# Hybrid decoder layer on one core: the z projection in three split passes, half-block weights, and statistics moved to ScalarE

**Profile.** How to read it: one execution, slowest core, us unless ns; L and a number is a source line. 1 busy time by engine, 2 the same in 40 slices (tenths; PEclk the granted TensorE clock), 3 DMA queues, 4 the chain that set the end, 5 groups by cost and what they waited for, 6 DMA issues and landing times. The chain is left out here.

```text
span 1731.6 us, 32559 instructions
## 1 busy us (share of the span) xinstructions
PE 1496.0 (86%) x13616; PEld 1179.0 (68%) x13617; DVE 926.9 (54%) x1076; ACT 624.5 (36%) x911; POOL 224.4 (13%) x177
## 2 busy tenths in 40 slices
PE   2699799979699999898999979944999999999960
PEld 1584444434399999776888868844888888888850
DVE  5446425375644444464332237845669557675817
ACT  1201022132122222342221123323768568685820
POOL 0006201010100000023100000000323223232310
PEclk9999899989899999999999989955999999999985
DMA  9544310200200000212111032335679777797625
GB/s 349 208 148 133 152 43 29 80 25 12 76 14 4 4 4 5 77 60 103 55 55 37 19 135 107 143 129 170 223 269 365 244 248 252 240 381 230 205 58 209
DMA packets 84302, 229.39 MB, mean 132 GB/s; under 512 B 5584, under 2 KB 16464, under 8 KB 81120
## 3 DMA queue, kind: packets, MB, share of 16 engines
q1 hardware_dynamic: 72672, 188.10, 29.7%
q0 software_dynamic: 7520, 27.33, 6.8%
q10 hardware_dynamic: 4000, 12.32, 2.0%
HBM read 194.18 MB, written 33.55 MB: 132 GB/s over the span
## 5 line engine op out<-in xcount | busy, mean ns | idle before, releaser
L560 PE MATMUL ps<-hT,ring 128*128 128x512 f32 x448 | 197.0, 599 | 10.3 <-PEq L131 10.3
L560 PEld LDWEIGHTS ps<-hT,ring 128*128 128x128 f32 x448 | 85.6, 192 | 120.4 <-issue 120.4
L1204 PE MATMUL ps<-hT_hi,g_hi 128*128 128x512 f32 x256 | 101.3, 396 | 0.5 <-DVE hT_lo L1164 0.5
L1204 PE MATMUL ps<-hT_lo,g_hi 128*128 128x512 f32 x256 | 99.6, 389 | 0.0
L1204 PE MATMUL ps<-hT_hi,g_lo 128*128 128x512 f32 x256 | 99.6, 389 | 0.0
L1754 DVE TENSOR_TENSOR wg_lo<-wg,wg_hi 128x2048 fp32r<-128x2048 f32 x32 | 73.5, 2301 | 8.7 <-DMA gate1b<-gate_scratch 4.4
L1714 ACT ACTIVATE xT<-ps,modc 128x128 f32<-128x128 f32 x208 | 75.6, 478 | 4.5 <-PE ps L1813 4.5
L1688 POOL DMA_INDIRECT acc_scratch<-yst,to x25 | 59.1, 2366 | 122.2 <-DVE yst L1780 122.2
L1754 DVE TENSOR_TENSOR wu_lo<-wu,wu_hi 128x2048 fp32r<-128x2048 f32 x32 | 71.7, 2283 | 0.6 <-ACT wu_hi L1725 0.6
L1754 DVE TENSOR_TENSOR wd_lo<-wd,wd_hi 128x2048 fp32r<-128x2048 f32 x32 | 71.8, 2285 | 0.0
L670 DVE TENSOR_TENSOR dz<-zraw 128x1024 f32<-128x1024 f32 x14 | 17.2, 1226 | 101.6 <-ACT zraw L604 101.5
(11 more groups left out here) (345 smaller groups left out, 3666.0 us busy)
## 6 DMA issues: line engine op xcount, KB each, us to landing
wg<-e_gate_dram SPq DMA_DIRECT2D x16, 2048.0 KB, 10.2
wu<-e_up_dram SPq DMA_DIRECT2D x16, 2048.0 KB, 10.5
wd<-e_down_dram SPq DMA_DIRECT2D x16, 2048.0 KB
mod_w<-w_mod_dram SPq DMA_DIRECT2D x24, 1024.0 KB, 5.3
ring<-w_in_dram SPq DMA_DIRECT2D x10, 1024.0 KB, 6.6
ring<-w_in_dram SPq DMA_DIRECT2D x16, 512.0 KB, 3.7
kt<-x_dram ACTq DMA_DIRECT2D x8, 512.0 KB, 6.3
ring<-w_out_dram SPq DMA_DIRECT2D x8, 512.0 KB, 5.9
```

Of the source, the lines that this page charges most:

```text
L560: ins = pe.matmul(bank(m % 4), ring[:, n // 2 % 3, n % 2, kc, :], hT[:, kc, h * 512:(h + 1) * 512], start=(kc == 0), stop=(kc == KC - 1))
L1204: ins = pe.matmul(bank(b + h), w[i][:, kc, :], x[o][:, kc, H[h]], start=(kc == 0 and m == 0), stop=(kc == chunks - 1 and m == 2))
```

**Old kernel.**

| | us |
|---|---|
| median of 3 executions | 1734.92 (1731.62 to 1738.68) |
| profiled execution, time | 1733.32 |
| profiled execution, span | 1731.6 |
| PE busy in the span | 1496.0 (86%) |
| DVE busy | 926.9 (54%) |
| ACT busy | 624.5 (36%) |
| mean HBM and DMA rate | 132 GB/s |

**Reference program.**

```python
def layer(x, c):
    mod = silu(c) @ w_mod + b_mod                       # 6 * 1024 columns
    shift1, scale1, gate1, shift2, scale2, gate2 = split(mod, 6)
    h = ln(x) * (1 + scale1) + shift1
    z = h @ w_in                                        # 38 blocks of 128 columns
    y_a = rwkv7_branch(z[:1792])                        # 14 blocks: token shift, decay, keys, delta-rule scan
    y_b = spatial_gating_branch(z[1792:2816])           # 8 blocks
    gate_a, gate_b = sigmoid(z[2816:3840]), sigmoid(z[3840:])   # 16 blocks
    mixed = (gate_a * (y_a @ w_branch_a) + gate_b * (y_b @ w_branch_b)) @ w_out
    x = layer_norm(ALPHA * x + (1 + gate1) * mixed)
    h = ln(x) * (1 + scale2) + shift2
    return layer_norm(ALPHA * x + (1 + gate2) * moe_ffn(h))     # top-2 of 16 experts

def rwkv7_branch(z):
    z = z + (prev_token(z) - z) * mu
    r, k, v, zw, za, zg = split(z)
    decay = exp(-exp(-softplus(-(w0 + tanh(zw) @ w2)) - 0.5))
    a, g = sigmoid(a0 + za @ a2), sigmoid(zg) @ g2
    kk = k * k_k / max(norm_of_head(k * k_k), 1e-12)
    k = k * (1 + (a - 1) * k_a)
    y = ln_of_head(wkv7_scan(r, decay, k, v, -kk, kk * a))
    return (y + sum_of_head(r * k * r_k) * v) * g
```

**Change tried.** In `prepare_recurrence` each float32 z product becomes three float32r products of split operands. ACT makes the upper parts of hT and of the weights, DVE subtracts to get the lower parts, and hT itself is given up after that. The weights come in half blocks of 256 KB through two buffers. The small projections run in two groups, ahead of the rounds. The upper part of hT goes to DRAM and comes back in `mix_branches`, in place of the split there; the lower part stays. Stores of g are issued by ACT and stores of the bonus by GpSimd. In the first phase x has four buffers, and half of the first modulation columns come from small matmuls, so that DVE accumulates 1024 columns of each row and no longer 2048. In `combine` the sums of x and of squares of tiles 1 to 7 are taken by ACT.

```diff
                     project_and_gate(tiles(s), env, yb_d, gate2_d)
-                    phase_ends(keep=["p_w_slot0", "p_w_slot1"])
+                    phase_ends(keep=["p_w_slot0", "p_w_slot1", "yb_out0", "yb_out1", "gate2_out"])
+                kept.close()
+                h_lo = tiles(through)("hT_lo", [P, KC, T], F32R, side="right")
...
@@ project_and_gate
-    xs, xn = kt[:, 0:2, :], kt[:, 2:4, :]
+    xs, xn = [kt[:, 0, :], kt[:, 1, :], at[:, 2, :], at[:, 3, :]], kt[:, 2:4, :]
...
+                if 3 <= n < KC + 3:
+                    sp.wait_ge(mod_cols, n - 2)
...
-            for i in range(2):
-                sp.wait_ge(yb_out[i], 32)
-            sp.wait_ge(gate2_out, 16)
...
+                w = mod_w[:, n % 3, :] if j else mod_w[:, n % 3, D:]
...
+            def columns_of_first(kc):
...
+                for c in range(KC):
+                    ins = pe.matmul(ps[:, 4, c:c + 1], mod_w[:, kc % 3, c * P:(c + 1) * P], cond[:, kc:kc + 1], start=(kc == 0 and c == 0), stop=(kc == KC - 1 and c == KC - 1))
...
-            mod_columns(0, 0, 4, 0)
-            mod_columns(0, D, 4, KC).then_inc(mod_mm, 1)
+            mod_columns(0, 0, 5, 0).then_inc(mod_mm, 1)
...
@@ prepare_recurrence, SyncE
+            for m in range(2, HALVES):
+                if m == 4:
+                    need(sp, h_hi=KC)
+                    sp.dma_start(hh_d, h_hi[:].bitcast(F32)).then_inc(hh_out, 16)
+                need(sp, w_hi=m - 1, w_lo=m - 1)
+                sp.dma_start(raw[m % 2], a["w_in"][m // 2][:, m % 2 * W:(m % 2 + 1) * W]).then_inc(w_slot[m % 2], 16)
...
@@ prepare_recurrence, TensorE
+                need(pe, z_evac=n - 1)
+                for m in (2 * n, 2 * n + 1):
+                    need(pe, w_hi=m + 1, w_lo=m + 1)
+                    for j in range(4):
+                        kc = 4 * (m % 2) + j
+                        if n == 0:
+                            need(pe, h_hi=kc + 1, h_lo=kc + 1)
+                        for h in range(2):
+                            for t, (w, x) in enumerate(((w_hi, h_hi), (w_lo, h_hi), (w_hi, h_lo))):
+                                ins = pe.matmul(bank(2 * (n % 2) + h), w[:, m % 2, j * P:(j + 1) * P], x[:, kc, H[h]],
+                                                start=(kc == 0 and t == 0), stop=(kc == KC - 1 and t == 2))
+                    ins.then_inc(S["p_z_half"], 1)
...
             z(2)
+            need(pe, thw=1, z_mixed=2, sg=1, lora_in=48)
+            lora_products(0)
+            lora_products(1)
+            z(3)
+            lora_products(2)
+            lora_products(3)
+            for p in range(NP):
+                if p:
+                    z(3 + 3 * p)
+                z(4 + 3 * p)
+                need(pe, sq=p + 1, lora_evac=3 * NP, bonus=p)
+                both(4, k["headones"], t1, "p_ss_mm")
+                if p + 1 < NP:
+                    z(5 + 3 * p)
+                need(pe, b1=p + 1, nrm=p + 1)
+                both(4, k["headones"], dz, "p_bs_mm")
...
@@ prepare_recurrence, ScalarE
+            def upper(*halves):
+                for m in halves:
+                    if m < HALVES:
+                        act.wait_ge(w_slot[m % 2], 16 * (m // 2 + 1))
+                        need(act, z_half=m - 1)
+                        act.copy(w_hi[:, m % 2, :], raw[m % 2]).then_inc(S["p_w_hi"], 1)
...
@@ prepare_recurrence, GpSimd
+                need(pool, bonus=p + 1)
+                pool.dma_start(bonus_d[p], bst[:]).then_inc(b_out, 16)
...
@@ prepare_recurrence, VectorE
+            def lower(*halves):
+                for m in halves:
+                    if m < HALVES:
+                        need(dve, w_hi=m + 1, z_half=m - 1)
+                        dve.tensor_tensor(w_lo[:, m % 2, :], raw[m % 2], w_hi[:, m % 2, :].bitcast(F32), ALU.subtract).then_inc(S["p_w_lo"], 1)
...
+                    mixed(2 + 3 * p)
+                    lower(8 + 6 * p)
+                    decay_sums(p)
+                    lower(9 + 6 * p)
+                    mixed(3 + 3 * p)
...
+                lower(10 + 6 * p, 11 + 6 * p)
...
+                link(dve.tensor_scalar(t1, t1, 1e-12, None, ALU.max))
+                lower(12 + 6 * p)
+                link(dve.reciprocal(t1, t1))
+                lower(13 + 6 * p)
...
@@ mix_branches
-            for kc in range(KC):
-                act.copy(h_hi[:, kc, :], hT[:, kc, :]).then_inc(S["h_hi"], 1)
...
+            for kc in range(KC):
+                pool.dma_start(h_hi[:, kc, :], hh_d[:, kc, :]).then_inc(hh_in[kc], 16)
...
-                dve.tensor_tensor(h_lo[:, kc, :], hT[:, kc, :], h_hi[:, kc, :].bitcast(F32), ALU.subtract).then_inc(S["h_lo"], 1)
...
@@ combine
+            def total(i):
...
+                act.activation(unused[:, 0, :], acc[:, i, :], ACT.Identity, accum_out=mv[:, i, 0:1]).then_inc(S["sum"], 1)
...
+            def squares(i):
...
+                act.activation(unused[:, 1, :], acc[:, i, :], ACT.Square, bias=mv[:, i, 0:1], accum_out=mv[:, i, 1:2]).then_inc(S["square"], 1)
```

More of the change, by code:

```diff
@@ L171, in build @@
             kept = through.enter_context(ExitStack())
-            hT = tiles(kept)("hT", [P, KC, T])
+            hT = tiles(kept)("hT", [P, KC, T], side="right")
             with ExitStack() as early:
@@ L193, in build @@
                 with ExitStack() as s:
-                    mix_branches(tiles(s), env, mix, mixed, h_lo, g_d, bonus_d, yb_d)
+                    mix_branches(tiles(s), env, mix, mixed, h_lo, hh_d, g_d, bonus_d, yb_d)
                     phase_ends()
@@ L225, in project_and_gate @@
     u, yb = at, bt[:, 0:2, :]
-    macc = [x.rearrange("p a t -> p (a t)") for x in (at[:, 2:4, :], kt[:, 0:2, :], bt[:, 2:4, :])]
+    macc = {j: x.rearrange("p a t -> p (a t)") for j, x in ((0, at[:, 1:2, :]), (1, kt[:, 0:2, :]), (2, bt[:, 2:4, :]))}
     stats = sb("stats", [P, NT, 2, 6])
@@ L238, in project_and_gate @@
     bsb = sb("bsb", [P, NP, P])
-    consts_in, x_in, x_norm, x_turned = sem("consts_in"), [sem("x_in0"), sem("x_in1")], sem("x_norm"), sem("x_turned")
+    consts_in, x_in, x_norm, x_turned = sem("consts_in"), [sem(f"x_in{i}") for i in range(4)], sem("x_norm"), sem("x_turned")
     x_stats, x_rstd, h_evac, h_ready = sem("x_stats"), sem("x_rstd"), sem("h_evac"), sem("h_ready")
@@ L286, in load_x @@
             def load_x(i):
[L287 to L292, removed]
+                if i >= 4:
+                    act.wait_ge(x_norm, i - 3)
+                act.dma_start(xs[i % 4], a["x"][i * P:(i + 1) * P, :]).then_inc(x_in[i % 4], 16)
+            for i in range(4):
+                load_x(i)
             act.wait_ge(consts_in, 48)
@@ L536, in _ @@
             sp.dma_start(lora[64:128, :], a["a2"]).then_inc(S["p_lora_in"], 16)
[L537 to L548, removed]
+            sp.dma_start(g2, a["g2"]).then_inc(S["p_lora_in"], 16)
+            for m in range(2, HALVES):
[4 more added lines that the diff above has]
+                sp.dma_start(raw[m % 2], a["w_in"][m // 2][:, m % 2 * W:(m % 2 + 1) * W]).then_inc(w_slot[m % 2], 16)
+            sp.wait_ge(hh_out, 16)
         @block.tensor
@@ L552, in z, with lora_products @@
             def z(n):
[L553 to L558, removed]
-                    for kc in range(KC):
-                        ins = pe.matmul(bank(m % 4), ring[:, n // 2 % 3, n % 2, kc, :], hT[:, kc, h * 512:(h + 1) * 512], start=(kc == 0), stop=(kc == KC - 1))
-                    ins.then_inc(S["p_z_mm"], 1)
+                need(pe, z_evac=n - 1)
[10 more added lines that the diff above has]
+                    ins.then_inc(S["p_z_half"], 1)
             def both(b, lhsT, rhs, done):
                 for h in range(2):
-                    ins = pe.matmul(bank(b + h), lhsT, rhs[:, h * 512:(h + 1) * 512], start=True, stop=True)
+                    ins = pe.matmul(bank(b + h), lhsT, rhs[:, H[h]], start=True, stop=True)
                 ins.then_inc(S[done], 1)
+            def lora_products(p):
+                for n, (w, x) in enumerate(((lora[0:64, :], wa[0:64, :]), (lora[64:128, :], wa[64:128, :]), (g2, sg[:]))):
+                    j = 3 * p + n
+                    need(pe, lora_evac=j - 1)
+                    both(4 + 2 * (j % 2), w[:, p * P:(p + 1) * P], x, "p_lora_mm")
             z(0)
@@ new lines, in _, with evac, lora_evac, exp_in @@
+        @block.scalar
+        def _(act):
+            def upper(*halves):
[4 more added lines that the diff above has]
+                        act.copy(w_hi[:, m % 2, :], raw[m % 2]).then_inc(S["p_w_hi"], 1)
+            def evac(n):
+                need(act, zero=1, z_mixed=n - 1, z_half=2 * n + 2)
+                act.copy(zraw[:, n % 2, 1:T + 1], banks(2 * (n % 2))).then_inc(S["p_z_evac"], 1)
+            def lora_evac(p):
+                for n in range(3):
+                    j = 3 * p + n
+                    need(act, lora_mm=j + 1)
+                    src = banks(4 + 2 * (j % 2))
+                    if n == 2:
+                        if p >= 2:
```

(150 more changed lines are left out.)

191 lines of the change are left out of this document (75 added, 116 removed).

**Effect.** Run time went down by 2.4%.

The kernel after takes 1691.0 us (median of 4 executions, 1689.6 to 1696.0) against 1733.3 us before (median of 4). The ratio is 0.9755, with a 95% interval of 0.9736 to 0.9774, so it is faster by 2.4%. The profiled spans are 1689.0 and 1731.6 us, 42.6 us apart.

The account below looks back on a forecast made before the run. The prediction took TensorE to bound the z stage (busy 226 of 257 us) and DVE to pace the head; -34 - 9 + 7 - 9 = -45 us gave 1690 us, range 1674 to 1710.

Parts of the forecast that it names:

- -34 us in the z stage: z stage: split products give back 40 us of TensorE, not all won; with the bonus store moved, 223 us, 34 less.
- -9 us in the head: Head, paced by DVE: four x buffers and half the accumulation shorten it until DMA limits, 9 us less.
- +7 us in the mix stage: Mix stage: no split, but fetching 6 MB takes 19 us against 11 us of the first product, adding 7 us.
- -9 us in the tail: Tail: DVE time a tile falls from 4.34 to 3.1 us without statistics and small operations, 9 us less over eight tiles.
- The stores: z stage: moving the bonus store off SyncE's queue ends one 20.7 us wait, 10 us of it on TensorE's path.
- 155 us of DVE work: z stage: DVE's 127 us plus 28 lower halves and eight lower parts of hT makes 155 us.
- rounds of 37 us: z stage: with two half buffers DVE and TensorE move in lockstep; a round takes an estimated 37 us, mostly DVE.
- fewer waits at the end and the new start-up would cancel: z stage: fewer waits before the barrier and the new start-up cancel, so no net change.
- a way to a slower kernel: z stage: 28 TensorE waits of 4 us behind long DVE operations eat 112 us, giving 1800 us; slower at all 0.03.
- 0.65 us estimated: z stage: estimated DVE time for each of the 28 lower halves, 0.65 us.

**Why the prediction came true, and where its terms were off.**

The forecast was 1690 us, made of -34 us in the z stage, -9 us in the head, +7 us in the mix stage and -9 us in the tail. The measured 1691.0 us comes from -43.7, -4.5, +9.7 and -4.8 us. The direction and the main gain were seen rightly, but that the total lies within 1 us is luck: a z term that was too small offsets two terms that were too large and one cost that was too small. Not one of the four terms was within 2 us.

**The main cause is TensorE time in the z stage.** Before, a block of z was 16 float32 matmuls of 512 columns and took 13.9 us. After, it is 48 float32r matmuls that follow each other at 0.227 us, 10.9 us in all. With the float32 products put back in the new kernel, and the round trip through DRAM with them undone, the stage takes 247.7 us instead of 213.2 us, with TensorE busy without a gap through its rounds. That is 34.5 us of the 43.7 us; the split was worth 14 * (13.9 - 10.9) = 42 us of TensorE at most. The other 9.2 us (256.9 to 247.7 us) are the new order and queues. Over the whole kernel the split is worth less than its stage shows: 2.9 us go back ahead of the stage, where TensorE waits for the first lower part of hT, and 8.8 us in the mix stage. The two profiled kernels, float32 and split, are 1712.2 and 1689.0 us long, so the split nets 23 us of the 42.6 us. The other 19 us are there with float32 products too: the stores and the order, the head, the tail, and 2.9 us ahead of the z stage, where the phase no longer ends with a wait for the stores of y (that this is the cause is read from the change and was not run alone).

**The stores are the second cause, and were forecast in size.** Before, SyncE had the stores of g and of the bonus behind its weight loads, and DVE once waited 20.7 us for its buffer, which TensorE felt as a wait of 10.1 us and a granted clock of 0.50 from 363 to 367 us. The forecast took 10 us for it. Moved to other queues in the kernel before, with nothing else changed, the stores gave 10.7 us of the stage (256.9 to 246.2 us) and a ratio of 0.992 (0.990 to 0.995), so with float32 products the regrouping of the small projections and the half blocks give nothing of their own. The split products in the old order were not run.

**The step that was mis-sized in the z stage: what lies around the rounds.** The forecast had 155 us of DVE work and rounds of 37 us; measured are 154.7 us and 37.8 us. It also said that fewer waits at the end and the new start-up would cancel. They did not. The part ahead of round 1 grows by only 4.6 us, although it now has all small projections and the split of hT in it, and the end of the stage, from the start of the last round, falls from 48.7 to 36.3 us: 7.8 us less for the two together. The two rounds give 59.4 + 52.2 - 75.6 = 36 us, which is already more than the 34 us forecast for the whole stage. With rounds of 37 us and nothing gained or lost around them the stage would be 219 us; the forecast said 223 us, and no part of the stage accounts for those last 4 us.

**TensorE and DVE now fill the rounds together.** In the forecast a round was mostly DVE. In two rounds of after, 75.6 us long, TensorE is busy for 72.9 us and DVE for 69.8 us. With the third product left out, a block costs TensorE a third less, but a round still takes 37.7 us, with DVE busy for 97% of it, so a shorter TensorE block alone gains nothing more there. The forecast named a way to a slower kernel, TensorE waiting in every half block for a lower half behind a long DVE operation, 28 waits of 4 us. It exists in a mild form: TensorE waits three times for a lower half, 4.1 us in all. The lower half of 512 columns takes 0.69 us, a little above the 0.65 us estimated. The Trainium skill, VectorE: DVE Perf Modes, section on the TRN2 errata, gives (N + 151) / 0.96 ns for a float32 addition of two tensors, 691 ns at 512; the trace agrees for this subtraction, with 692 ns as the median of 28.

**The head gave half of its term, since its path changed.** The forecast let the head shorten with DVE's work until the DMA engines are full; they were 87% busy over 71.4 us, which leaves 9 us. The accumulation did fall from 2.34 to 1.28 us a row. But two things stood in the way. First, up to the last tile of x that DVE waits for, the DMA engines were 95% busy before and still are, and with four buffers that wait ends at 45.2 us instead of 43.7 us. Second, the forecast charged nothing for the work that moved to TensorE. There 16 products of one column take 3.41 us a row, and with the transposes a tile takes 5.0 us, hardly less than the 5.2 us of DVE before. Behind the wait for x the trace shows no engine waiting for a load; TensorE starts on its closing column products at 58.3 us. DVE was done at 53.5 us, and the transposes alone would have let it start at about 54.3 us (an estimate, from the last tile's normalisation at 52.3 us and 1.97 us of transposes). That is 4 us of the 4.5 us that are missing. What the head did gain is mostly in those closing products, 16 instead of 32, which take 3.55 us instead of 6.99 us. This reading is from the two traces; no kernel with the head alone changed was run.

**The DRAM round trip costs 9.7 us, not 7.** The forecast took 19 us for 6 MB, less 11 us of product, which is 8 us and was put down as 7. It let the product hide the load from its start, but the first chunk lands only 8.1 us after its issue, and others up to 19.0 us after theirs, beside 1.75 MB of other loads that the forecast did not count. The matmuls wait 8.4 us, and the first ones run at a granted clock of 0.50, behind 6.7 us without a matmul. With float32 z products, where ScalarE and DVE split hT on the spot, it takes 557.9 us from the start of the recurrence to that of the output projection, against 566.7 us with the round trip and 556.9 us before. Holding the load of y and those behind it back made the median chunk land in 6.7 us instead of 15.1 us, but then y came late, and the kernel took 0.977 of before, against 0.9755 with y first. The Trainium skill, DMA: Bandwidth & Descriptors, section Rules for kernel authors, says that spreading transfers over issuing engines brings no bandwidth, since all of them run on the same 16 DMA engines. The trace agrees: the chunks, issued by GpSimd, land in less than half the time once SyncE's loads are held back.

**The tail gained 1.5 us a tile but paid at its start.** A tile takes 2.83 us of DVE instead of 4.34 us; over seven intervals that is 10.6 us, near the 9 us forecast. The forecast put the start at nothing. But DVE puts the mean of tile 1 ahead of applying tile 0, so it waits for a load that lands 11.2 us after the stage begins, where before began to apply tile 0 at 9.2 us; and the first interval then takes 5.1 us, as ScalarE's sums have no lead yet. That takes back 12.5 - 9.2 = 3.3 us and 5.1 - 2.8 = 2.3 us, and the stage gained 4.8 us. This reading is from the two traces; no kernel with the order changed was run.

**What to carry to other kernels.**

Where TensorE bounds a stage in float32, three float32r products of split operands take about 0.68 us for 512 columns against 0.87 us. In this kernel the gain stood because DVE, which makes the lower parts, stayed just below TensorE's new, shorter time; shortening TensorE's blocks further left the rounds as they were. Cut a stage into its front, its rounds and its end before summing, and set each against the same part of before. Work that moves from one engine to another has a price on the second: charge it there before counting the gain on the first. A tensor parked in DRAM to save a split must be charged with everything else that loads at the same moment, and with the time until its first piece lands.

**What the hardware showed that was not expected.**

TensorE begins the z stage and the mix stage of the kernel after at a granted clock of 0.50, that is 1.2 of 2.4 GHz, after 10.4 us and 6.7 us without a matmul. Matmuls of 512 columns follow each other there at 0.43 us instead of 0.227 us (windows of the kernel after; the clock is the number behind the brackets of POOL):

```profile
206.35:209.70 3.35, 3.35 (x8) 2.67 (x9) 3.35 (x4) 3.35 (x5) 0.00 (x0) 0.50 0.88 251
209.70:240.00 30.30, 30.30 (x134) 25.08 (x134) 13.45 (x14) 10.64 (x13) 0.00 (x0) 1.00 0.51 191
687.10:690.90 3.80, 3.76 (x9) 2.85 (x10) 1.15 (x2) 2.22 (x3) 0.00 (x0) 0.50 1.09 409
```

So the wait ahead of each of these two stages cost more than its length: the 3.35 us of the first window at half the clock are 3.35 / 2 = 1.7 us of lost work. With two products instead of three TensorE waited up to 6.5 us at a time for lower halves, and the mean granted clock of the z stage was 0.86 instead of 0.95, which makes the spared work look smaller in busy time than it was.

A DVE operation beside a product of two tensors on GpSimd took longer than alone. With two products instead of three, one lower half started at 319.03 us and took 2.77 us, where 0.69 us is usual, and GpSimd's product ran from 318.48 to 321.25 us. The product that updates k, 128x1024 in float32, took 2.80 us in every round of after, and GpSimd had started one of its own 0.6 to 0.7 us before it. In the one round of before where the 20.7 us wait had moved it away from GpSimd's product, it took 1.23 us, and 2.80 us in the others:

```profile
274.71 2.80 DVE L695 TENSOR_TENSOR kt<-kt,bst 128x1024 f32<-128x1024 f32 x1
...
345.44 1.23 DVE L695 TENSOR_TENSOR kt<-kt,bst 128x1024 f32<-128x1024 f32 x1
```

```profile
274.03 2.39 POOL L646 TENSOR_TENSOR t<-kk 128x1024 f32<-128x1024 f32 x1 [91.35 <-DVE kk L691]
...
323.97 1.89 POOL L646 TENSOR_TENSOR t<-kk 128x1024 f32<-128x1024 f32 x1 [31.01 <-DVE kk L691]
```

A sum over a tile by ScalarE's accumulation has a second instruction behind it, 0.19 us each, which the trace shows under the name ACTIVATION_READ_ACCUMULATOR.
